# Layer-norm gain, mean and shift of the residual: from passes of two engines to rows of the next map's product

## What was changed

The residual's norm is split. VectorE multiplies `ht` by the gain in pieces (`gain`), the row scale goes into the addition of the next map's result (`rsa`), and mean and shift enter that map's accumulation as one more product: `row_x` holds the mean's row and ones, `row_w` the gain's and shift's rows, each in three rows of high and low parts. The first block's last norm becomes one VectorE pass per piece. In the memory softmax the normalization moves from VectorE to ACT, and ACT loads its exponential table ahead. At the end a spread, a product and one VectorE operation per piece replace the lines of ACT and the gains and shifts. The pool weights go to a place that is free earlier and are fetched after the step `keT`; `r_silu` changes places with them. Constants, semaphores and slot counts are left out here.

```diff
             wait_step_taken(pool, ("keT", 2))
+            pool.dma_start(pool_w, A["pool_w"][0].rearrange("g (c p) d -> p (g c) d", p=P)).then_inc(pool_in, 16)
...
-            pool.wait_ge(sums, SUMS["on"] + 1)
-            pool.dma_start(pool_w, A["pool_w"][0].rearrange("g (c p) d -> p (g c) d", p=P)).then_inc(pool_in, 16)
...
-            pool.wait_ge(wfin_in, 16)
-            for tb in range(2):
-                for n, half in enumerate(halves(tb)):
-                    pool.wait_ge(lined, 2 * tb + n + 1)
-                    nc.gpsimd.tensor_tensor(half, half, wfin[:, 1024 * n:1024 * n + 1024], ALU.mult).then_inc(h_scaled, 1)
...
-            for l in range(2):
-                line_params(l)
-                for tb in range(2):
-                    for n, half in enumerate(halves(tb)):
-                        pool.wait_ge(lined, 4 * (l + 1) + 2 * tb + n + 1)
-                        link(nc.gpsimd.tensor_tensor(half, half, lng[:, 1024 * n:1024 * n + 1024], ALU.mult))
-                        nc.gpsimd.tensor_tensor(half, half, lnb[:, 1024 * n:1024 * n + 1024], ALU.add).then_inc(h_scaled, 1)
-                pool.wait_ge(h_scaled, 4 * (l + 2))
-            line_params(2)
-            for n, (g, tb) in enumerate((g, tb) for g in range(4) for tb in range(2)):
-                if (g, tb) in TAIL_POOL:
-                    pool.wait_ge(lined, 12 + n + 1)
-                    link(nc.gpsimd.tensor_tensor(ht[:, tb, cols(g)], ht[:, tb, cols(g)], lng[:, cols(g)], ALU.mult))
-                    nc.gpsimd.tensor_tensor(ht[:, tb, cols(g)], ht[:, tb, cols(g)], lnb[:, cols(g)], ALU.add).then_inc(tail_pool, 1)
+            nc.gpsimd.memset(ln_rows, 0.0).then_inc(rows_zero, 1)
+            pool.wait_ge(rows_zero, 1)
+            for l in range(3):
+
+                g_row, b_row = A["ln_g_2"][0][l], A["ln_b_2"][0][l]
+                if l > 0:
+                    pool.wait_ge(gained, 8 * l)
+                    pool.wait_ge(row_w_made, l)
+                pool.dma_start(lng, g_row.partition_broadcast(P)).then_inc(ln_in, 16)
+                pool.dma_start(ln_rows[0:3], g_row.partition_broadcast(3)).then_inc(ln_in, 16)
+                pool.dma_start(ln_rows[3:6], b_row.partition_broadcast(3)).then_inc(ln_in, 16)
...
+            def row_product(o, tb, g, stop):
+
+                nc.tensor.matmul(o, row_x[:, P * tb:P * tb + P], row_w[:, cols(g)], start=True, stop=stop)
+
+            def rows_ready(l):
+                pe.wait_ge(row_x_made, l + 1)
+                pe.wait_ge(row_w_made, l + 1)
...
+                    if opens and seed is not None:
+                        row_product(o, tb, seed, False)
...
+            rows_ready(0)
+            broad_piece(p0, 0, t0, 0, kept, (0, 1), True, False, attended_mem, 0)
...
+                if g == 0:
+                    rows_ready(1)
                 for i in range(2):
                     ffn_down(g, i)
+            spread_step("l2", 512)
+            rows_ready(2)
+            for g in range(4):
+                for tb in range(2):
+                    open_tile(ph["end"].t0 + 2 * g + tb, 0)
+                    ins = nc.tensor.matmul(tile_ps(ph["end"].t0 + 2 * g + tb, 512), row_x[:, P * tb:P * tb + P], row_w[:, cols(g)],
+                                           start=True, stop=True)
+                ins.then_inc(piece_done, 1)
...
+            def row_w_high(l):
+                act.wait_ge(ln_in, 48 * (l + 1))
+                copy(row_w[:], ln_rows).then_inc(row_w_hi, 1)
+
+            def row_x_high(l):
+                act.wait_ge(row_x_raw, l + 1)
+                copy(row_x[:], rstd[:, 0:SEQ]).then_inc(row_x_hi, 1)
...
-            def line_halves(l):
-                act.wait_ge(diag, DIAG[f"l{l}"] + 1)
-                for tb in range(2):
-                    for n in range(2):
-                        line(4 * (l + 1) + 2 * tb + n, ht[:, tb, 1024 * n:1024 * n + 1024], tb)
-                        yield
...
+            def mem_norm(j):
+                k = HEADS["mem"] + j
+                s = both(sb_s[:, k % 2])
+                act.wait_ge(mem_inv, j + 1)
+                wait_step_taken(act, ("mem_s", j))
+                for tb in range(2):
+                    ins = copy(s[:, tb], s[:, tb], scale=small[:, 16 * (k % 2) + 6 + tb:16 * (k % 2) + 7 + tb])
+                ins.then_inc(pnorm, 1)
...
-            act.wait_ge(diag, DIAG["l2"] + 1)
-            for g in range(4):
-                for tb in range(2):
-                    line(12 + 2 * g + tb, ht[:, tb, cols(g)], tb)
+            row_x_high(2)
...
+            def ln_turns(name, l):
+                yield from slots(10)
+                row_w_low(l)
+                yield from slots(2)
+                for g in range(3):
+                    turned_low(name, 2 * g)
+                    yield from slots(2)
+                    turned_low(name, 2 * g + 1)
+                    yield
+                    gain(l, g)
+                    yield from slots(5)
...
+            def row_w_low(l):
+                dve.wait_ge(row_w_hi, l + 1)
+                V.scalar_tensor_tensor(out=row_w[:], in0=row_w[:].bitcast(F32), scalar=w_low, in1=ln_rows, op0=ALU.mult, op1=ALU.add).then_inc(row_w_made, 1)
+
+            def row_x_raws(l):
+                V.tensor_scalar(rstd[:, 0:SEQ], rsb[:, 1], of_mean[l], of_one[l], ALU.mult, ALU.add).then_inc(row_x_raw, 1)
+
+            def row_x_lows(l):
+                dve.wait_ge(row_x_hi, l + 1)
+                V.scalar_tensor_tensor(out=row_x[:], in0=row_x[:].bitcast(F32), scalar=x_low, in1=rstd[:, 0:SEQ], op0=ALU.mult, op1=ALU.add).then_inc(row_x_made, 1)
+
+            def gain(l, g):
+
+                dve.wait_ge(ln_in, 48 * (l + 1))
+                for tb in range(2):
+                    V.tensor_tensor(ht[:, tb, cols(g)], ht[:, tb, cols(g)], lng[:, cols(g)], ALU.mult).then_inc(gained, 1)
+
+            def scale_for_sum():
+                link(V.tensor_scalar(rsa, rs, ALPHA, None, ALU.mult))
...
+                yield from slots(4)
+                dve.wait_ge(wfin_in, 16)
+                for g in range(4):
+                    for tb in range(2):
+                        part = ht[:, tb, cols(g)]
+                        V.scalar_tensor_tensor(out=part, in0=part, scalar=rs[:, tb:tb + 1], in1=wfin[:, cols(g)],
+                                               op0=ALU.mult, op1=ALU.mult).then_inc(h_scaled, 1)
                         yield
...
                 take_spread("l0", 512)
+                row_x_raws(0)
+                yield
+                row_x_lows(0)
+                scale_for_sum()
+                gain(0, 3)
                 yield
...
-                softmax_norm(("mem_s", j), HEADS["mem"] + j, True)
+                k = HEADS["mem"] + j
+                wait_step_taken(dve, ("mem_s", j))
+                sm = small[:, 16 * (k % 2):16 * (k % 2) + 8]
+                V.reciprocal(sm[:, 6:8], sm[:, 4:6]).then_inc(mem_inv, 1)
...
-                    add_group(t0 + 2 * g, g, ALPHA)
+                    add_group(t0 + 2 * g, g, rsa)
...
+                row_x_raws(1)
+                yield
+                row_x_lows(1)
+                scale_for_sum()
...
+            def gains_side():
+                for g in range(4):
+                    gain(1, g)
+                    yield
...
+            side[0] = gains_side()
             straight(f, 1, 1, ev_ff(0))
+            finish()
+            row_w_low(1)
             ff_loop(0, 1)
-            dve.wait_ge(h_scaled, 12)
+            dve.wait_ge(gained, 16)
             with dve.Fori(0, 2) as i:
                 for q in range(2):
-                    body(f.b0 + 44 + 6 * q, i * 12, f.t0 + 44 + 2 * q, i, lambda ts, td: ev_add(ALPHA)(ts, td, 2 * q, i), 6)
+                    body(f.b0 + 44 + 6 * q, i * 12, f.t0 + 44 + 2 * q, i, lambda ts, td: ev_add(rsa)(ts, td, 2 * q, i), 6)
+            row_w_low(2)
...
+            def tail_side():
+                for g in range(3):
+                    yield from slots(14 if g == 0 else 12)
+                    gain(2, g)
+
+            side[0] = tail_side()
             for q in range(4):
                 body(f.b0 + 68 + 44 + 6 * q, 0, t1 + 2 * q, 0, lambda ts, td: add_group(ts, q, None), 6)
+            finish()
             ln_moments("l2")
             ln_scales("l2")
-            V.tensor_copy(small[:, 9:10], nm[:, 0:1]).then_inc(diag, 1)
-            dve.wait_ge(ln_in, 96)
-            for n, (g, tb) in enumerate((g, tb) for g in range(4) for tb in range(2)):
-                if (g, tb) not in TAIL_POOL:
-                    dve.wait_ge(lined, 12 + n + 1)
-                    link(V.tensor_tensor(ht[:, tb, cols(g)], ht[:, tb, cols(g)], lng[:, cols(g)], ALU.mult))
-                    V.tensor_tensor(ht[:, tb, cols(g)], ht[:, tb, cols(g)], lnb[:, cols(g)], ALU.add).then_inc(tail_dve, 1)
-
+            ln_spread("l2")
+            gain(2, 3)
+            take_spread("l2", 512)
+            row_x_raws(2)
+            row_x_lows(2)
```

(8 more changed lines are left out.)

## What the kernel has to compute

```python
def hybrid_layer(h, ...):                      # first block, h with 16 meta tokens ahead
    ...
    o_pool = multiscale_pool(pu, pool_w, pool_scale)      # 4 groups, windows 2, 4, 8, 16
    mixed = jnp.concatenate([o_gla, o_pool], axis=-1)
    h = h + mixed @ w_out
    z = rmsnorm(h, norm2_w) @ mlp_w1
    return h + jnp.square(jax.nn.relu(z)) @ mlp_w2

x = rmsnorm(h, final_norm_w)[:, N_META:]

def layer_norm(x, g, b):
    mu = x.mean(-1, keepdims=True)
    var = jnp.square(x - mu).mean(-1, keepdims=True)
    return (x - mu) * lax.rsqrt(var + LN_EPS) * g + b

# second block; ALPHA = 2 ** 0.25
y = hybrid_mixer(x, w_in[l], ...)
x = layer_norm(ALPHA * x + y, ln_g[l, 0], ln_b[l, 0])
y = mem_cross_attention(x, mem, w_q_mem[l], w_kv_mem[l], w_o_mem[l])   # 4 heads, 256 memory tokens
x = layer_norm(ALPHA * x + y, ln_g[l, 1], ln_b[l, 1])
y = swiglu(x, w_ffn_in[l], w_ffn_out[l])                               # hidden width 5632
x = layer_norm(ALPHA * x + y, ln_g[l, 2], ln_b[l, 2])
```

## Where the time went without the edit

| | before |
|---|---|
| median of 3 runs | 2701.77 us (2699.2 to 2702.32) |
| the profiled execution | 2703.15 us, span 2701.4 us |
| TensorE busy (matmul) | 2636.7 us, 98% |
| VectorE busy | 1577.5 us, 58% |
| ACT busy | 1192.3 us, 44% |
| POOL busy | 83.4 us, 3% |
| low part of a piece on VectorE, all forms | x876, mean 1234 ns |
| last matmul ends | 2681.58 us |
| granted TensorE clock, mean | 0.992 |

### One profiled run, no edit

One profiled execution on the slowest core, in us unless ns is written; L12 is line 12 of the kernel. 1 busy time (PEld: TensorE's weight loads), 2 busy tenths in 40 slices (PEclk: granted clock), 3 DMA queues, 4 the chain that ended last, 5 costly groups with the idle time before them and its releaser, 6 DMA issues.

```text
span 2701.4 us, 45402 instructions
## 1 busy us (share of the span) xinstructions
PE 2636.7 (98%) x17940; PEld 2430.1 (90%) x17940; DVE 1577.5 (58%) x2101; ACT 1192.3 (44%) x1550; POOL 83.4 (3%) x66
## 2 busy tenths in 40 slices
PE   7999999999999999999999999998899999999997
PEld 6998889889899898898998999987799988999985
DVE  4544755555555455555754565656866654666655
ACT  5643445434344344533444454444544443444433
POOL 1000000000000000000000010003300000000000
PEclk9999999999999999999999999999999999999998
DMA  7654456566565565564444555564477755766652
GB/s 237 174 170 133 146 178 184 187 187 186 187 187 186 186 186 187 175 203 135 146 135 145 156 187 189 198 205 156 122 208 184 186 184 187 187 178 178 175 195 101
DMA packets 468051, 473.87 MB, mean 175 GB/s; under 512 B 9152, under 2 KB 384048, under 8 KB 466768
## 3 DMA queue, kind: packets, MB, share of 16 engines
q1 hardware_dynamic: 465632, 461.41, 56.3%
q0 software_dynamic: 2304, 10.82, 1.1%
HBM read 470.02 MB, written 2.10 MB: 175 GB/s over the span
## 4 chain that ended last, share of the span: by engine, by line
PE 94%; DVE 3%; ACT 1%; DMA 1%; issue 0%; SPq 0%; ACTq 0%; DVEq 0%
PE ps L624 19%; PE ps L626 19%; PE ps L625 19%; PE ps L643 11%; PE ps L644 11%; PE ps L645 11%; DVE w_lo L1845 1%; PE ps L1001 1%; PE ps L1056 1%; PE ps L1050 1%; DMA raw<-in_w_kv_mem 1%; PE ps L704 1%; ACT w_hi L1258 0%; PE ps L1021 0%; DMA region<-in_pool_w 0%
## 5 line engine op out<-in xcount | busy, mean ns | idle before, releaser
L1845 DVE TENSOR_TENSOR w_lo<-raw,w_hi 128x1024 fp32r<-128x1024 f32 (+1 forms) x876 | 1073.0, 1234 | 898.2 <-ACT w_hi L1258 895.3
L1258 ACT ACTIVATE w_hi<-raw 128x1024 fp32r<-128x1024 f32 (+1 forms) x876 | 913.9, 1050 | 1029.0 <-PE ps L626 529.7
L624 PE MATMUL ps<-xa,w_hi 128*128 128x256 f32 (+2 forms) x4048 | 1158.2, 286 | 14.1 <-DVE w_lo L1845 8.8
L626 PE MATMUL ps<-xa,w_lo 128*128 128x256 f32 (+2 forms) x4048 | 1145.9, 283 | 0.0
L625 PE MATMUL ps<-xa,w_hi 128*128 128x256 f32 (+2 forms) x4048 | 1142.5, 282 | 0.0
L624 PEld LDWEIGHTS ps<-xa,w_hi 128*128 128x128 f32 x4048 | 765.6, 189 | 25.5 <-issue 9.2
L625 PEld LDWEIGHTS ps<-xa,w_hi 128*128 128x128 f32 x4048 | 769.3, 190 | 1.3 <-issue 0.2
L626 PEld LDWEIGHTS ps<-xa,w_lo 128*128 128x128 f32 x4048 | 767.3, 190 | 0.0
L643 PE MATMUL ps<-w_hi,xb 128*128 128x512 f32 x1056 | 420.0, 398 | 0.2 <-DVE xb L2443 0.2
L644 PE MATMUL ps<-w_lo,xb 128*128 128x512 f32 x1056 | 417.7, 396 | 0.0
L645 PE MATMUL ps<-w_hi,xb 128*128 128x512 f32 x1056 | 417.5, 395 | 0.0
(11 more groups left out here) (276 smaller groups left out, 1686.7 us busy)
## 6 DMA issues: line engine op xcount, KB each, us to landing
raw<-in_mlp_w SPq DMA_DIRECT2D x128, 1024.0 KB
raw<-in_w_in SPq DMA_DIRECT2D x110, 1024.0 KB
raw<-in_w_ffn_in SPq DMA_DIRECT2D x176, 512.0 KB
raw<-in_w_ffn_out SPq DMA_DIRECT2D x40, 1024.0 KB
raw<-in_w_out SPq DMA_DIRECT2D x32, 1024.0 KB
raw<-in_w_kv_mem SPq DMA_DIRECT2D x8, 1024.0 KB
raw<-in_w_o_dsa SPq DMA_DIRECT2D x8, 1024.0 KB
raw<-in_w_o_moba SPq DMA_DIRECT2D x8, 1024.0 KB
```

What stands on the lines that cost most here:

```text
L624: nc.tensor.matmul(o, hi, x_hi, start=opens and ci == 0, stop=False)
L626: ins = nc.tensor.matmul(o, lo, x_hi, start=False, stop=closes and ci == 3)
L1258: return nc.scalar.activation(dst, src, ACT.Copy, **kw)
L1845: V.tensor_tensor(w_lo[:, ps_ % CUT, 0:n], raw[:, bs % RAW, n * half:n * half + n], w_hi[:, ps_ % CUT, 0:n].bitcast(F32), ALU.subtract).th ...
```

## Timing with the edit

New time over old: 0.9916, so faster.

The kernel after the change takes 2678.83 us (median of 4 runs, 2677.4 to 2680.12) against 2700.85 us before: 22.0 us less, a ratio of 0.9916 with a 95% interval of 0.9904 to 0.9928.

The account below looks back on a forecast made before the run. TensorE, busy 2636.7 of 2701.4 us, was taken as the bound, so only its waits, added work and the tail count. Terms: 8 + 5 + 2 + 4 + 2 - 4 = 17 us less, 2684 us, range 2672 to 2694.

Parts of the forecast that it names:

- The memory attention: Its softmax keeps TensorE waiting 12.2 us; without POOL's passes and with the ACT moves, this wait shrinks by about 8 us.
- the clock: Lower granted clock (0.84, 0.76) after the memory-attention and feed-forward waits; shorter waits return about 2 us for both.
- The feed-forward start: TensorE's 8.8 us wait shrinks by only about 5 us, as VectorE takes eight gain products and a low-part pass.
- the way to the other side: VectorE falls behind, stalling TensorE some 10 us each at feed-forward start and output maps; 2708 us; chance of slower 0.03.
- The pool weights: Fetched early, they remove TensorE's 5.2 us wait for them, perhaps 4 us of it net.
- The row products: TensorE gets 16 more products ahead of the tail, 0.23 us apart, costing 3.7 us in all.
- The tail: After TensorE's last matmul: spread, small steps, product and eight additions, about 11 us from 2685.4, ending 2 us sooner.
- the two ACT moves: At the memory softmax, normalization on ACT and exponential table loaded ahead, counted with POOL's removal toward the 8 us.

## Afterwards

### Why the forecast held, and where its terms missed

**The main cause.** Most of the 22.0 us come from taking POOL's passes off the residual, because they slowed VectorE beside them. With those passes at the first two layer norms cut to one column each and all else as before, the kernel took 2680.45 us against 2700.77 us, 20.3 us less. With idle passes of POOL, on scratch that nothing waits for, put back in the two stages of the changed kernel (41 us in all, against 44 us before) it took 2698.86 us, 20.0 us more than without them. ACT's lines over the residual, cut to one column with POOL's passes whole, gave only 3.5 us. In the trace of the kernel before, the 24 low parts between 1846 and 1955 us fall into two kinds: 17 touch no pass of POOL and took 1222 ns in the mean, seven do and took 2901 ns. The timeline of the kernel before shows the collision itself:

```profile
1847.53 2.39 POOL L574 TENSOR_TENSOR ht<-ht,region 128x1024 f32<-128x1024 f32 x1 [96.73 <-ACT ht L1369]
...
1848.87 2.14 DVE L1845 TENSOR_TENSOR w_lo<-raw,w_hi 128x1024 fp32r<-128x1024 f32 x1
...
1850.01 3.25 POOL L575 TENSOR_TENSOR ht<-ht,region 128x1024 f32<-128x1024 f32 x1
...
1851.11 0.41 DVE L2424 TENSOR_TENSOR region<-ps,rsb 128x256 f32<-128x256 f32 x1
```

The low part starts 1.05 us before POOL's multiplication ends and takes 2.14 us in place of its usual 1.22, about 1 us more. POOL's next pass, begun while the low part runs, takes 3.25 us. The product at 1851.11 reads one input from PSUM and takes its usual 0.41 us in the midst of that pass. The Trainium skill (SBUF — State Buffer, "Who interferes with whom") says that a VectorE instruction with two SBUF inputs contends with a GpSimd instruction that reads SBUF, that the later one blocks until the first ends, and that VectorE instructions with at most one SBUF input, outside the two-port modes, are spared. This timeline agrees: 1.05 us of waiting and 1.22 us of work would be 2.27 us, 2.14 were measured, and the product was spared with its 0.41 us. The normalization, a scalar multiplication in SBUF, suffered as well: 878 ns in the mean before, 350 ns with POOL's passes cut. It reads one tensor only; by which path POOL held it up no run here shows.

**The memory attention.** The forecast gave 8 us to the shorter wait of 12.2 us. TensorE's waits in this stage fell from 12.9 to 4.1 us, so the size held; the changed kernel is 7.4 us further ahead past it, because row products lie here too. Shortening this wait returned nothing of the clock, though the forecast counted on it: TensorE worked 3.3 us at half clock behind it, before as after. And part of the reason given was wrong: the forecast counted the move of the normalization to ACT and the early load of the exponential table as help. With both undone in the changed kernel it took 2674.62 us, 4.2 us less by the medians. Without POOL, VectorE normalizes in 0.35 us per operation, while in the changed kernel the four ACT operations of a pair of heads take 1.70 us together and lie ahead of the next high part of a weight piece. The early table load (1.28 us) sits in front of a high part too, and TensorE then waited 1.2 us at the spread (the product with ones that lays the tokens' scales on every partition); left alone, the table is loaded while ACT is idle. In the one trace of each kernel the clock also stayed at 1.00 where that of the changed kernel fell to 0.91. How the 4.2 us divide between the two moves stays open, as they were undone together.

**The feed-forward start.** The forecast gave 5 us, since VectorE took over eight gain products and a low part of rows there. It measured 9.0 us, of which 7.4 is the fall of the wait from 8.8 to 1.4 us; the rest, 1.6 us, fits the clock, which was 0.76 in the ten microseconds behind the wait before and 1.00 behind the short one. The term was too small because the load on VectorE was mis-sized: the eight products cost 0.69 us each, but the stage also lost the slowdown beside POOL, and VectorE's busy time in it fell from 55.9 to 49.1 us. So the way to the other side that the forecast named, VectorE falling behind by some 10 us here and in the output maps, did not come; its 2708 us was not what its own terms give either, as 20 us on 2684 us make 2704.

**The pool weights.** The forecast took 4 us net from a wait of 5.2 us. Fetching them early alone brought the kernel before to 2694.21 us, 6.6 us less, and its trace 7.7 us ahead past that point. The missing part is the clock: in the ten microseconds in which TensorE resumed, the granted clock was 0.66 before and 1.00 with the early fetch. The forecast had counted such a return at the two other waits (2 us for both) and not here.

**The row products.** They were priced at 3.7 us for 16. The eight of the feed-forward output map took 1.9 us, so the price of one, 0.23 us, held. Six of the other eight lie in the memory stage, where TensorE's busy time grew by 1.4 us, from 69.19 to 70.54 us, at the same price.

**The tail.** Forecast 2 us less, measured 0.7. The steps came as listed, but in place of the about 11 us that the forecast gave them together they took 12.0 us (2663.07 to 2675.03). It named no price for the spread, which took 2.05 us, nor for the first pair of products, 1.3 us. TensorE had stood still for 4.8 us and worked at half clock (0.50) from there to the end. VectorE ends 1.3 us sooner, measured from its first addition; the rest goes to the last store, which ends 3.4 us after VectorE in place of 2.8.

**In sum** the forecast was 2684 us with a range of 2672 to 2694; measured were 2678.83 us. The direction and the mechanism held; too small were the terms of the pool weights and of the feed-forward start, too large was that of the tail, and the credit for the two ACT moves was wrong. The gains measured singly, 20.3 us for POOL's passes and 6.6 us for the pool weights, come to more than the 22.0 us of the whole change: the row products and the two ACT moves took a part back.

### What to carry to other kernels

Look for the waits of the bounding engine first, and then for operations beside them that take longer than the same form elsewhere: a low part of 1712 ns in the mean against 1222 was the sign here, though POOL was busy only 3% of the span. A pass handed to POOL isn't free when VectorE works from SBUF at the same time; 24 more VectorE products of 0.69 us were far cheaper than POOL's passes beside it. And test the parts of a change singly: one part gave 20 us and another, in the same change, cost about 4 us.

### What the runs showed of the hardware that was not expected

A standstill of TensorE can cost more than its length. After 5.2 us of waiting for the pool weights the granted clock was 0.66 over the next ten microseconds; without that wait the run was 7.7 us ahead. Even in the memory stage of the changed kernel, with 4.1 us of waits in pieces of at most 1.8 us, it fell to 0.91 over 20 us (3.4 us of them at half clock), and it stayed at 1.00 in the one trace with 1.7 us of waits.

Idle passes of POOL, 128x512 or 128x1024 values multiplied by themselves, stretched VectorE's ten gain products from 686 to 1786 ns in the mean, 2.6 times. The low parts that touched such a pass took 2148 ns, those that touched none 1221 ns.
